# Weights in transfers of 2 MB, fewer unread matmuls, and four more gather buffers in an encoder layer on eight cores

**Profile.** The page is one execution under the profiler, slowest core; times in us unless marked ns, Lnnn a source line. Parts: engine busy times, 40 slices in busy tenths (PEclk is TensorE's granted clock), DMA queues, the critical chain, the costliest instruction groups (busy, mean ns, idle before and its releaser), DMA issues.

```text
span 932.2 us, 10216 instructions; the slowest of 8 cores (923.8 to 932.2 us)
## 1 busy us (share of the span) xinstructions
PE 683.2 (73%) x3468; PEld 328.9 (35%) x3468; DVE 310.1 (33%) x615; ACT 212.5 (23%) x423; POOL 188.6 (20%) x171
## 2 busy tenths in 40 slices
PE   0665659789999999999785992454624649989984
PEld 0321015456535652223222330443624417333431
DVE  4101001301331111000123268998889994000003
ACT  1720041300001101012002112988809203100000
POOL 4000000000000000000000032887313382445510
PEclk9986568769887887899775775777766869999998
DMA  8999999999999999999999999999999999999992
GB/s 264 344 335 343 342 334 334 342 340 328 338 347 333 330 334 345 339 341 344 341 338 336 340 334 336 302 343 341 341 324 336 341 329 345 341 327 332 335 330 97
DMA packets 46300, 306.34 MB, mean 329 GB/s; under 512 B 8540, under 2 KB 8540, under 8 KB 9078
## 3 DMA queue, kind: packets, MB, share of 16 engines
q1 hardware_dynamic: 25005, 181.17, 57.5%
q0 software_dynamic: 19712, 122.55, 39.0%
q10 hardware_dynamic: 1532, 1.97, 0.7%
HBM read 325.21 MB, written 0.52 MB: 349 GB/s over the span
## 4 chain that ended last, share of the span: by engine, by line
PE 40%; DMA 32%; DVE 11%; issue 10%; POOL 4%; SPq 1%; DVEq 1%; ACT 1%; ACTq 0%; POOLq 0%
DMA slot<-w_ada 16%; PE ps L1247 10%; DMA gathered<-peer_v,index 7%; PE ps L1170 5%; DMA slot<-w_in 5%; PE ps L1389 4%; PE ps L1226 4%; DVE gathered L984 3%; PE ps L1532 3%; DMA gathered<-peer_u,expert 3%; POOL gathered L508 2%; PE ps L1341 2%; PE ps L1229 2%; DMA slot<-w_kt 2%; PE ps L1521 2%
## 5 line engine op out<-in xcount | busy, mean ns | idle before, releaser
L508 POOL DMA_INDIRECT gathered<-peer_u,expert x64 | 100.9, 1576 | 622.3 <-PE ps L1247 529.8
L1170 PE MATMUL ps<-slot,cond_pad 128*32 128x512 f32 x704 | 120.0, 801 | 68.5 <-DMA slot<-w_ada 68.4
L984 DVE SCALAR_TENSOR_TENSOR gathered<-gathered,u_twice 128x2048 f32<-128x2048 f32 x64 | 143.7, 2290 | 9.8 <-DMA gathered<-peer_u,expert 3.0
L1532 PE MATMUL ps<-gathered,w_slot 128*64 128x512 f32 x512 | 113.1, 594 | 12.0 <-DMA gathered<-peer_v,index 10.0
L516 POOL DMA_INDIRECT gathered<-peer_v,index x64 | 71.6, 1119 | 68.8 <-PE ps L1532 48.5
L1170 PEld LDWEIGHTS ps<-slot,cond_pad 128*32 128x32 f32 x704 | 21.3, 127 | 141.7 <-issue 141.1
L1532 PEld LDWEIGHTS ps<-gathered,w_slot 128*64 128x64 f32 x512 | 42.2, 137 | 81.9 <-issue 81.9
L656 ACT ACTIVATE hot<-iota,minus_id 128x128 f32<-128x128 f32 x176 | 53.2, 388 | 3.5 <-ACT hot L658 2.2
L723 DVE TENSOR_TENSOR mods<-ps,mods 128x512 f32<-128x512 f32 x6 | 4.2, 692 | 123.1 <-PE ps L1170 122.3
L1121 DVE TENSOR_TENSOR z<-ps,g_row 128x512 f32<-128x512 f32 x2 | 1.4, 682 | 129.4 <-PE ps L1532 129.4
L1497 PE MATMUL ps<-hot_e,hot 128*128 128x128 f32 x128 | 20.9, 333 | 29.3 <-ACTq L659 21.4
(11 more groups left out here) (292 smaller groups left out, 761.3 us busy)
## 6 DMA issues: line engine op xcount, KB each, us to landing
slot<-w_ada SPq DMA_DIRECT2D x88, 1024.0 KB, 20.4
slot<-w_in SPq DMA_DIRECT2D x44, 1024.0 KB, 18.7
slot<-w_out SPq DMA_DIRECT2D x16, 1024.0 KB, 22.0
slot<-w_q SPq DMA_DIRECT2D x16, 1024.0 KB, 27.0
gathered<-w_ada POOLq DMA_DIRECT2D x8, 1024.0 KB
xn<-x_nat SPq DMA_DIRECT2D x4, 1024.0 KB, 11.7
slot<-w_kt SPq DMA_DIRECT2D x4, 1024.0 KB, 18.4
sk_t<-subkeys ACTq DMA_DIRECT2D x1, 1024.0 KB, 11.1
```

Of the source, the lines that this page charges most:

```text
L508: pool.indirect_dma_start(gathered[s][:, :], None, pu_d[:, :], bass.IndirectOffsetOnAxis(ap=expert[:, j:j + 1], axis=0)).then_inc(gathered ...
L984: dve.scalar_tensor_tensor(gathered[s][:, :], gathered[s][:, :], 1.0, u2_twice[:, :], ALU.mult, ALU.mult, accum_out=dots[:, j:j + 1]).then ...
L1170: mm = pe.matmul(ps[32 * c:32 * c + 32, ADA_BANK, :], cond_pad[:, k, :], w[:, c, :], start=k == 0, stop=k == KD - 1)
L1532: mm = pe.matmul(outs[c], w_slot[:, chunk, :], gathered[s][:, c * CH:(c + 1) * CH], start=chunk == CHUNK_ORDER[0], stop=chunk == CHUNK_ORD ...
```

**Timings so far.**

| | us |
|---|---|
| median of 3 runs | 932.73 (931.08 to 936.51) |
| profiled execution, its own time | 933.72 |
| its span on the slowest core (core 0) | 932.2 |
| spans of the eight cores | 923.8 to 932.2 |

**Computes.**

```python
def reference(x, c, w_ada, ...):
    mod = silu(c) @ w_ada + b_ada                       # (1, 6 * 2048)
    sh1, sc1, g1, sh2, sc2, g2 = split(mod, 6)
    u = LN(x) * (1 + sc1) + sh1                         # x is (512, 2048)
    y = hybrid_mixer(u, w_in, ..., w_out)               # conv group + mLSTM, 2048 -> 6160 -> 2048
    x = post_norm(ALPHA * x + g1 * y)
    u = LN(x) * (1 + sc2) + sh2
    # PEER: 8 heads x 16 experts of 16384 per token
    scores = (u @ w_q) . subkeys;  expert, gate = two-stage top 16 of scores
    act = gelu(sum_d u[t, d] * peer_u[expert[t, k], d])
    y = sum_k gate[t, k] * act[t, k] * peer_v[expert[t, k], :]
    return post_norm(ALPHA * x + g2 * y)
```

**Patch.**

`LOADS` are sent two at a time: the host lays the weights out in the order of `LOADS`, the rows of two loads side by side, so a transfer is 128 rows of 16 KB into two neighbouring slots. It waits until both slots are free and counts on one semaphore for the pair. The unread matmuls ahead of the last chunk become two instead of four, and read `w_slot` instead of `hot`. The gathers of `peer_v` have 16 buffers: the 12 and the four places of `hot`, which open when the last job `w7` is done. The order of the chunks begins with 16 full ones (8 to 23) instead of 12.

```diff
-BUSY, HOLD = 8, 4
+BUSY, HOLD = 8, 2
...
-LAST_CHUNKS, G_SLOTS = 8, 12
-CHUNK_ORDER = (list(range(LAST_CHUNKS, LAST_CHUNKS + G_SLOTS)) + [c for c in CHUNK_ORDER if c >= LAST_CHUNKS + G_SLOTS]
+LAST_CHUNKS, FIRST_CHUNKS, G_SLOTS = 8, 16, 12
+CHUNK_ORDER = (list(range(LAST_CHUNKS, LAST_CHUNKS + FIRST_CHUNKS)) + [c for c in CHUNK_ORDER if c >= LAST_CHUNKS + FIRST_CHUNKS]
                + list(range(LAST_CHUNKS)))
...
+V_FIRST, V_SLOTS = GATHER[("v", CHUNK_ORDER[0])], 16
+
+def gather_slot(n):
+    i = (n - V_FIRST) % V_SLOTS
+    return n % G_SLOTS if n < V_FIRST else (V_FIRST + i) % G_SLOTS if i < G_SLOTS else i
...
-    ada_d = dram("w_ada", [6, KD, P, D])
+    weights_d = dram("weights", [len(LOADS) // 2, P, 2 * D])
+    late_d = dram("w_ada_late", [KD - G2_FIRST, P, D])
...
+        gather_at += [PR, GT + 8 * KB] + [slot_at[s] for s in HOT_SLOTS]
...
-            for n, name in enumerate(LOADS):
+            for n in range(0, len(LOADS), 2):
                 s = SLOT[n]
-                before = [m for m in range(n) if SLOT[m] == s]
-                if before:
-                    await_used(sp, before[-1])
-                elif s >= 8:
+                for slot in (s, s + 1):
+                    last = [m for m in range(n) if SLOT[m] == slot]
+                    if last:
+                        await_used(sp, last[-1])
+                if s >= 8 and not last:
                     sp.wait_ge(job_done, JOB["pu7" if s < 12 else "hv1"] + 1)
-                dst = slots[s][:, :, :]
-                sp.dma_start(dst.rearrange("p k c -> p (k c)") if name[0] in ADA else dst, load_src(name)
-                             ).then_inc(slot_in[s], 16)
+                sp.dma_start(slot_pairs[s // 2][:, :, :, :].rearrange("p i k c -> p (i k c)"), weights_d[n // 2]).then_inc(pair_in[s // 2], 16)
...
                 if n < G_SLOTS:
                     await_used(pool, gather_after[n])
-                elif GATHERS[n - G_SLOTS][0] == "u":
-                    pool.wait_ge(dotted, GATHERS[n - G_SLOTS][1] + 1)
+                elif last is None:
+                    pool.wait_ge(job_done, JOB[f"w{OWN // GROUP - 1}"] + 1)
+                elif GATHERS[last][0] == "u":
+                    pool.wait_ge(dotted, GATHERS[last][1] + 1)
...
             def loaded(name):
-                pe.wait_ge(slot_in[SLOT[LOAD[name]]], 16 * (USE[LOAD[name]] + 1))
+                pe.wait_ge(pair_in[SLOT[LOAD[name]] // 2], 16 * (USE[LOAD[name]] + 1))
...
-                    keep_busy("fold_z2", HOLD)
+                    keep_busy("fold_z2", HOLD, w_slot[:, 0:CH // OWN, :])
```

More of the change, by code:

```diff
@@ L133 @@
 assert len(JOB) == len(JOBS)
+assert all(n % 2 == SLOT[n] % 2 and SLOT[n - n % 2] // 2 == SLOT[n] // 2 for n in range(len(LOADS)))
 BANK_USES = {name: sum(BANK[other] == BANK[name] for other in JOBS[:JOB[name]]) for name in JOBS}
@@ L152 @@
 GATHER = {name: n for n, name in enumerate(GATHERS)}
+V_FIRST, V_SLOTS = GATHER[("v", CHUNK_ORDER[0])], 16
+def gather_slot(n):
+    i = (n - V_FIRST) % V_SLOTS
+    return n % G_SLOTS if n < V_FIRST else (V_FIRST + i) % G_SLOTS if i < G_SLOTS else i
+G_SLOT = [gather_slot(n) for n in range(len(GATHERS))]
+G_USE = [G_SLOT[:n].count(G_SLOT[n]) for n in range(len(GATHERS))]
+G_LAST = [max((m for m in range(n) if G_SLOT[m] == G_SLOT[n]), default=None) for n in range(len(GATHERS))]
 AT_RANK, AT_LOOK, AT_PLACE, AT_HOT, AT_INDEX = 31, 33, 41, 43, 52
@@ L187, in build_layer @@
     c_d = dram("c", [P, KD])
-    ada_d = dram("w_ada", [6, KD, P, D])
+    weights_d = dram("weights", [len(LOADS) // 2, P, 2 * D])
+    late_d = dram("w_ada_late", [KD - G2_FIRST, P, D])
     b_ada_d = dram("b_ada", [NC, 6, CH])
-    in_d = dram("w_in", [len(IN_CHUNKS), PARTS, P, PART_K, CH])
-    kt_d = dram("w_kt", [PARTS, P, HEADS, CH])
     wg_d = dram("w_gate", [P, KD, 32])
@@ L199, in build_layer @@
     norm_d = dram("norm_w", [HEADS * DV])
-    out_w_d = dram("w_out", [NC, PARTS, P, PART_K, CH])
-    wq_d = dram("w_q", [NC, PARTS, P, PART_K, CH])
     sk_d = dram("subkeys", [P, 2 * PH, NK])
@@ L218, in build_layer @@
         slot_at = [base + 8 * KB * i for i in range(8)] + [XN + 8 * KB * i for i in range(4)] + [UT, UT + 8 * KB]
-        slots = [at(f"slot{s}", [P, PART_K, CH], slot_at[s]) for s in range(SLOTS)]
-        slots_ada = [at(f"slot_ada{s}", [P, D], slot_at[s]) for s in range(SLOTS)]
+        slot_pairs = [at(f"slot_pair{i}", [P, 2, PART_K, CH], slot_at[2 * i]) for i in range(SLOTS // 2)]
+        slots = [slot_pairs[s // 2][:, s % 2, :, :] for s in range(SLOTS)]
         xn = at("xn", [P, NT, D], XN)
@@ L343, in build_layer @@
         assert len(gather_at) == G_SLOTS
-        gathered = [at(f"gathered{i}", [P, D], gather_at[i]) for i in range(G_SLOTS)]
+        gather_at += [PR, GT + 8 * KB] + [slot_at[s] for s in HOT_SLOTS]
+        gathered = [at(f"gathered{i}", [P, D], a) for i, a in enumerate(gather_at)]
         ps = ctx.enter_context(nc.psum_tensor("ps", [P, 8, CH], F32))
@@ L355, in build_layer @@
         c_in = sem("c_in")
-        slot_in = [sem(f"slot_in{s}") for s in range(SLOTS)]
+        pair_in = [sem(f"pair_in{i}") for i in range(SLOTS // 2)]
         slot_free = [sem(f"slot_free{s}") for s in range(SLOTS)]
@@ L387, in build_layer @@
         gexp_asked, gexp_made, picked = (sem(n) for n in ("gexp_asked", "gexp_made", "picked"))
-        gathered_in = [sem(f"gathered_in{i}") for i in range(G_SLOTS)]
+        gathered_in = [sem(f"gathered_in{i}") for i in range(V_SLOTS)]
         summed, late_added = sem("summed"), sem("late_added")
@@ L399, in build_layer @@
         block = ctx.enter_context(nc.Block())
[L401 to L409, removed]
         def await_used(eng, n):
@@ L493, in _ @@
             for n, (table, j) in enumerate(GATHERS):
-                s = n % G_SLOTS
+                s, last = G_SLOT[n], G_LAST[n]
                 if n < G_SLOTS:
                     await_used(pool, gather_after[n])
-                elif GATHERS[n - G_SLOTS][0] == "u":
-                    pool.wait_ge(dotted, GATHERS[n - G_SLOTS][1] + 1)
-                elif GATHERS[n - G_SLOTS][0] == "g2":
-                    k = GATHERS[n - G_SLOTS][1]
+                elif last is None:
+                    pool.wait_ge(job_done, JOB[f"w{OWN // GROUP - 1}"] + 1)
+                elif GATHERS[last][0] == "u":
+                    pool.wait_ge(dotted, GATHERS[last][1] + 1)
+                elif GATHERS[last][0] == "g2":
+                    k = GATHERS[last][1]
                     pool.wait_ge(ada_done, len(ADA)) if k == KD - 1 else pool.wait_ge(late_added, k - G2_FIRST + 1)
                 else:
-                    pool.wait_ge(summed, CHUNK_ORDER.index(GATHERS[n - G_SLOTS][1]) + 1)
+                    pool.wait_ge(summed, CHUNK_ORDER.index(GATHERS[last][1]) + 1)
                 if table == "u" and j // TOPK + 1 > waited:
@@ L511, in _ @@
                 elif table == "g2":
-                    pool.dma_start(gathered[s][:, :], ada_d[G2, j]).then_inc(gathered_in[s], 16)
+                    pool.dma_start(gathered[s][:, :], late_d[j - G2_FIRST]).then_inc(gathered_in[s], 16)
                 else:
@@ L981, in take_dot @@
                 n = GATHER[("u", j)]
-                s = n % G_SLOTS
-                dve.wait_ge(gathered_in[s], 16 * (n // G_SLOTS + 1))
+                s = G_SLOT[n]
+                dve.wait_ge(gathered_in[s], 16 * (G_USE[n] + 1))
                 dve.scalar_tensor_tensor(gathered[s][:, :], gathered[s][:, :], 1.0, u2_twice[:, :], ALU.mult, ALU.mult,
@@ L1179, in add_late_ada @@
                 n = GATHER[("g2", k)]
-                s = n % G_SLOTS
-                pe.wait_ge(gathered_in[s], 16 * (n // G_SLOTS + 1))
+                s = G_SLOT[n]
+                pe.wait_ge(gathered_in[s], 16 * (G_USE[n] + 1))
                 for c in range(NC):
@@ L1502, in _, with keep_busy @@
                 add_late_ada(k)
-            def keep_busy(name, n):
+            def keep_busy(name, n, src):
                 unread = claim(name)
                 for _ in range(n):
-                    pe.matmul(unread, ident[:, :], hot[0][:, 0:LOOK, :].rearrange("p t n -> p (t n)"), start=True, stop=True)
+                    pe.matmul(unread, ident[:, :], src.rearrange("p t n -> p (t n)"), start=True, stop=True)
             pe.wait_ge(dotted, PICKS - 3)
-            keep_busy("y1", BUSY)
+            keep_busy("y1", BUSY, hot[0][:, 0:LOOK, :])
             pe.wait_ge(wgt_split, 1)
             finish(pe.matmul(claim("wt")[:, 0:OWN], split[:, 2, :], pair[:, :], start=True, stop=True))
-            keep_busy("y1", 2)
+            keep_busy("y1", 2, hot[0][:, 0:LOOK, :])
             for g in range(OWN // GROUP):
@@ L1529, in add_rows @@
             def add_rows(chunk, columns):
-                s = GATHER[("v", chunk)] % G_SLOTS
+                s = G_SLOT[GATHER[("v", chunk)]]
                 for c in columns:
@@ L1537, in _ @@
                 n = GATHER[("v", chunk)]
```

(13 more changed lines are left out.)

**Estimate beforehand.** The prediction took the kernel to be bound by its DMA transfers nearly everywhere. From 932.7 us it took 1.9 for the unread matmuls and 1.5 for the longer rows, giving about 929.3 us, range 921 to 936.

**After the run.** Change in run time: -0.57%.

| | before | after |
|---|---|---|
| median, us (11 runs each) | 932.73 | 927.66 (925.41 to 929.81) |
| ratio, 95% interval | | 0.9943 (0.9928 to 0.9957) |
| spans of the eight cores, profiled execution | 923.8 to 932.2 | 919.4 to 924.4 |
| mean of those spans | 928.8 | 921.9 |
| mean GB/s of the cores, 300 to 400 us | 337.6 | 343.6 |

A forecast was written before the change was run, and what follows sets the result against it.

The forecast's parts named there:

- faster by over 0.5%: Whole kernel: outcome given a 0.40 chance, largely for a transfer rate that rises with the row.
- within 0.5%: Whole kernel: outcome given a 0.48 chance, a time within 0.5% of the kernel before.
- the 1.5 us for the pairs of loads: Weight transfers: 16 KB rows save 1.5 us in the sum, from a claim of 1 or 2 us at most.
- the loss by pairing: Weight slots: freeing each with its neighbour costs up to one 3 us transfer of prefetch, expected to hide.
- DMA bounds the kernel: Nearly everywhere: 16 DMA engines 1.00 busy from 23 to 560 and 790 to 910 us, at 333 to 341 GB/s.
- the limit lies behind the queues: Weights and gathered rows cost equal engine time per MB, so larger rows gain 1 or 2 us at most.
- reason for the chance of faster: Weights' stage: a rate rising with the row, 1% over 536 us, would give 5 us more.
- the prefetch lost by freeing slots in pairs: Weight slots: up to one 3 us transfer of prefetch is lost, but hides with 6 MB queued.
- The way to a slower kernel named in the prediction: Late paired frees where TensorE lags; some five stages each lose 3 us, partly regained: 938 us; slower by over 0.5%: 0.12.
- two unread matmuls fewer give 1.85 us: Kernel's end: four unread matmuls took 3.70 us on the path, two take 1.85 us, saving 1.85 us.
- four more gather buffers bring nothing: Gathers of peer_v: queue waited 48.5 us for buffers, yet engines stayed full, so no gain on the slowest core.

**Why the prediction was right, and which term was mis-sized.**

The main cause of the gain is the length of the row: the pairs of loads alone, with rows of 16 KB, made the kernel 2.4 us faster, and the same pairs with rows of 8 KB 0.1 us. The prediction gave 929.3 us, range 921 to 936; measured were 927.66 us, 5.3 us under the kernel before by the ratio (0.9943, interval 0.9928 to 0.9957), where 3.4 us were forecast. It gave a 0.40 chance to "faster by over 0.5%", which happened; its own forecast lay in the band to which it gave 0.48, "within 0.5%". The mis-sized term is the 1.5 us for the pairs of loads: the longer rows brought more than that, and the loss by pairing, put at nothing, was there too. That the two partly cancel is luck. Point by point:

- **That DMA bounds the kernel.** It holds. All 16 engines are 1.00 busy in the stages of the weights before and after, and in the last stage while rows of `peer_v` stream.
- **That the limit lies behind the queues, so that rows of 16 KB bring 1 or 2 us at most.** This is the mis-sized part. With the pairs of loads alone the kernel took 931.07 us against 934.12 on the same chip, ratio 0.9974 (0.9958 to 0.9989): 2.4 us, after what the pairing lost, with 342.8 GB/s in the mean of the cores from 300 to 400 us. With the same 2 MB transfers and pairs, but rows of 8 KB, it took 934.01 us (0.9999) at 339.2 GB/s. In the mean of the cores' spans the pairs alone were 3.1 us earlier than the kernel before, and with rows of 8 KB not at all. On a second chip the pairs with the 16 buffers, but with four unread matmuls, had a ratio of 0.9950 (0.9926 to 0.9974), 4.7 us. The reason given had a gap: weights and gathered rows cost the same time per MB, but both were rows of 8 KB, and two streams of equal rows can't show what a longer row does. The packets themselves tell it: 16 KB packets of weights moved 21.5 GB/s per engine on core 0, 8 KB packets 21.2. Where the queue is full the rate is about 1% higher (342.0 against 338.4 GB/s in the whole change from 100 to 536 us), and 1% over 536 us of weights, 5 us, is what the prediction had only as its reason for the chance of faster. The Trainium skill, "HBM Reference", section "Specifications (TRN2)", puts the share of one core at about 358 GB/s when both cores of a pair stream; the page after has 352 GB/s of HBM reads over the span, where before it was 349. By that figure a ceiling was close but not reached, and the trace agrees. Both pages count the same 325.21 MB read, about 20 MB above what the DMA engines moved, for a reason that no run shows; so the two rates differ by the spans alone.
- **That the prefetch lost by freeing slots in pairs hides behind 6 MB of queued transfers.** (A load landed 20.4 us after its issue, which at 338 GB/s is 6.9 MB.) It does while TensorE keeps up, and not elsewhere; the prediction put this at nothing. In the kernel with the pairs alone, core 4 at a granted clock of 1.00 had its DMA engines at 0.99 from 240 to 250 us; core 7 of the same execution, at 0.71 in the 10 us before and then 0.81, had them at 0.56, 4.4 us lost. With loads of 1 MB a core with clocks of 0.71 and 0.81 stood at 0.98 in that window. In that execution of the pairs alone the engines idled 7.4 us per core from 20 to 560 us, against 0.2 before, and the last dot product with rows of `peer_u` ended no earlier than before (768.7 against 768.1 us); with the whole change they idled 1.6 us and it ended at 763.7. Over twelve executions of the pairs alone, cores with a mean clock under 0.815 had a mean span of 928.0 us and the others 923.9; in the kernel before it was 928.8 and 928.3. That fits, though it doesn't show which of clock and time moves the other. The way to a slower kernel named in the prediction exists; it takes back part of what the longer rows bring, on some cores and in some executions.
- **That two unread matmuls fewer give 1.85 us.** (These are matmuls just ahead of the last chunk whose results nobody reads.) They took 1.98 us instead of 3.70, and from the last gathered packet to the end it is 15.8 us instead of 17.3: 1.6 us, nearly as forecast. On the slowest core alone it can drown: with this end and loads of 1 MB the kernel took 933.10 us against 934.12, ratio 0.9999 (0.9982 to 1.0016), though the mean core was 1.3 us earlier.
- **That four more gather buffers bring nothing.** No run shows a gain. The gather queue waits 32.9 us for buffers on core 4, instead of 44.7 on the same core before, and the DMA engines were full before. With pairs and two unread matmuls but 12 buffers the ratio was 0.9931 (0.9904 to 0.9958), with all of the change on that chip 0.9935 (0.9909 to 0.9960).

The parts seen on one chip, 0.26% for the pairs and 1.6 us or 0.17% for the unread matmuls, add to 0.43%; the whole is 0.57% with an interval from 0.43 to 0.72%. What is between lies with the pairs rather than with the end: on the second chip the whole change had 0.9935, with four unread matmuls again 0.9950, a step of 0.15% for the end as on the first chip, which leaves 0.50% for the pairs (with the buffers, of which no gain shows). Why they bring more there may be that TensorE lags less: the mean clock was 0.832 in the executions of the whole change when it was first measured and 0.836 on the second chip, against 0.821 with the pairs alone on the first, and in the traces the engines idled 1.6 and 1.8 us from 20 to 560 us against 7.4. These are single traces and overlapping intervals: it is argued, not shown, and noise remains possible.

**What to carry to other kernels.**

Where the DMA engines are full, a transfer can still become cheaper: lay the data out so that each partition's row is longer (here 16 KB instead of 8 KB), and compare the rate at full share, not the share. Two streams with rows of one length say nothing about another length. When buffers are freed in larger pieces, look for the stretch where the consumer is slowest at its lowest granted clock: that is where the queue ran dry here, and a profile with a fast clock didn't show it. Look at the rate over a whole stage too: windows in which the queue is full hide what was lost between them.

**What the runs showed of the hardware that was not expected.**

- Rows of 16 KB instead of 8 KB raised a saturated stream, with all eight cores reading, from 339.2 to 342.8 GB/s per core at the same transfer size (300 to 400 us, one trace each; from 100 to 200 us from 338.5 to 342.0). On a second chip rows of 16 KB ran at 338.1 to 339.9 GB/s from 300 to 400 us, and no trace has its rate with rows of 8 KB.
- Freeing slots in pairs let the DMA engines fall to shares of 0.45 to 0.75 for 10 us on the six cores whose granted clock was 0.71 from 230 to 240 us and 0.81 in the next 10 us. Four cores of paired kernels at 0.90 to 0.95 and then 0.81 stayed at 0.98 to 1.02.
- Two transfers of 1 MB, one to partitions 0 to 63 and one to 64 to 127, back to back on one queue, ran at 218 GB/s against 342 for transfers to all 128 with the same rows; the kernel took 1219.87 us. That the second half follows directly behind the first did not make them overlap.
- The same kernel before took 934.12 us on one chip and 943.69 us on another (1.0% apart), so kernels are compared only with their neighbour on the same chip.
